# A residual written in two pieces, fewer unread products, and four transposes moved into the convolution layer's output projection

**Trace summary.** One profiled execution on the slowest core, in us unless ns is written; L12 is line 12 of the kernel. 1 busy time (PEld: TensorE's weight loads), 2 busy tenths in 40 slices (PEclk: granted clock), 3 DMA queues, 4 the chain that ended last, 5 costly groups with the idle time before them and its releaser, 6 DMA issues.

```text
span 2228.2 us, 43510 instructions
## 1 busy us (share of the span) xinstructions
PE 2176.5 (98%) x16324; PEld 1999.6 (90%) x16324; DVE 1507.0 (68%) x2455; ACT 1011.1 (45%) x1364; POOL 475.0 (21%) x514
## 2 busy tenths in 40 slices
PE   7999999999999999999999999999999999989999
PEld 7998779989899888799899977899799999769999
DVE  7884878847688667688588748788465455645553
ACT  4334555544455442555443345555443343444442
POOL 3220005500145232055122200155023100101330
PEclk9999999999999999999999999999999999889999
DMA  5555135564555643255645550355545555104554
GB/s 182 185 183 188 58 118 172 188 212 157 194 170 184 202 155 121 69 179 182 208 160 184 189 189 20 129 183 189 198 151 169 177 163 179 39 1 151 184 184 141
DMA packets 299904, 350.28 MB, mean 157 GB/s; under 512 B 7588, under 2 KB 254950, under 8 KB 299814
## 3 DMA queue, kind: packets, MB, share of 16 engines
q1 hardware_dynamic: 298070, 347.05, 47.5%
q10 hardware_dynamic: 1360, 1.77, 0.2%
q0 software_dynamic: 384, 0.24, 0.0%
HBM read 346.35 MB, written 2.68 MB: 157 GB/s over the span
## 4 chain that ended last, share of the span: by engine, by line
PE 90%; DVE 4%; ACT 3%; DMA 2%; issue 1%; ACTq 0%; SPq 0%; DVEq 0%
PE ps L2136 25%; PE ps L2138 25%; PE ps L2137 25%; PE ps L2498 2%; PE ps L2469 1%; PE ps L2445 1%; PE ps L2456 1%; ACT w_hi L1138 1%; DVE w_lo L1557 1%; PE ps L2230 1%; PE ps L2225 1%; PE ps L2226 1%; PE ps L953 1%; DMA raw<-in_ffn_w_in_dram 1%; DMA raw<-in_sc_w_in_dram 1%
## 5 line engine op out<-in xcount | busy, mean ns | idle before, releaser
L1557 DVE TENSOR_TENSOR w_lo<-raw,w_hi 128x2048 fp32r<-128x2048 f32 (+4 forms) x311 | 697.6, 2243 | 463.2 <-ACT w_hi L1138 463.1
L2136 PE MATMUL ps<-a_hi,w_hi 128*128 128x256 f32 (+1 forms) x3176 | 898.1, 283 | 5.3 <-DVE w_lo L1557 4.8
L2138 PE MATMUL ps<-a_hi,w_lo 128*128 128x256 f32 (+1 forms) x3176 | 897.1, 282 | 0.0
L2137 PE MATMUL ps<-a_lo,w_hi 128*128 128x256 f32 (+1 forms) x3176 | 897.0, 282 | 0.0
L1138 ACT CAST w_hi<-raw 128x2048 fp32r<-128x2048 f32 (+3 forms) x319 | 589.9, 1849 | 562.6 <-PE ps L2138 528.2
L2136 PEld LDWEIGHTS ps<-a_hi,w_hi 128*128 128x128 f32 x3176 | 600.3, 189 | 7.9 <-DVE w_lo L1557 5.1
L2138 PEld LDWEIGHTS ps<-a_hi,w_lo 128*128 128x128 f32 x3176 | 600.9, 189 | 0.0
L2137 PEld LDWEIGHTS ps<-a_lo,w_hi 128*128 128x128 f32 x3176 | 597.7, 188 | 0.1
L2046 POOL TENSOR_TENSOR hs<-sg,cv 128x256 f32<-128x256 f32 x88 | 67.4, 766 | 676.9 <-DVE cv L1882 676.9
L2053 POOL CAST hid_hi<-hs 128x256 f32 (+3 forms) x132 | 135.8, 1029 | 324.2 <-DVE hs L1928 309.9
L2138 PE MATMUL ps<-w_hi,hid_lo 128*128 128x512 f32 x480 | 189.8, 395 | 0.0
(11 more groups left out here) (339 smaller groups left out, 2755.5 us busy)
## 6 DMA issues: line engine op xcount, KB each, us to landing
raw<-in_ffn_w_in_dram SPq DMA_DIRECT2D x88, 1024.0 KB, 5.1
raw<-in_attn_w_qkv_dram SPq DMA_DIRECT2D x71, 1024.0 KB, 5.0
raw<-in_ffn_w_out_dram SPq DMA_DIRECT2D x32, 1024.0 KB, 5.0
raw<-in_ffn_w_gate_dram SPq DMA_DIRECT2D x22, 1024.0 KB, 5.1
raw<-in_ffn_w_up_dram SPq DMA_DIRECT2D x22, 1024.0 KB, 5.1
raw<-in_ffn_w_down_dram SPq DMA_DIRECT2D x16, 896.0 KB, 4.7
raw<-in_sc_w_in_dram SPq DMA_DIRECT2D x12, 1024.0 KB, 5.4
raw<-in_ffn_w_out_dram SPq DMA_DIRECT2D x16, 768.0 KB, 4.3
```

What stands on the lines that cost most here:

```text
L1557: dve.tensor_tensor(o, src, hi.bitcast(F32), ALU.subtract).then_inc(lo_ready, 1)
L2136: pe.matmul(o, wh, xh, start=start, stop=False)
L2137: pe.matmul(o, wh, xl, start=False, stop=False)
L2138: return pe.matmul(o, wl, xh, start=False, stop=stop)
```

**Starting point.**

| What | Value |
|---|---|
| Median of the runs | 2230.7 us |
| Profiled execution, its own time | 2230.04 us |
| Its span in the profile | 2228.2 us |
| PE busy | 2176.5 us (98%) |
| DVE busy | 1507.0 us (68%) |
| ACT busy | 1011.1 us (45%) |
| PE's share of the chain that ended last | 90% |
| Mean granted clock of TensorE | 0.987 of full |

**Task.**

```python
def conformer_conv_mixer(x, w_pw1, b_pw1, w_dw, b_dw, ln_g, ln_b, w_pw2, b_pw2):
    a, g = jnp.split(x @ w_pw1 + b_pw1, 2, axis=-1)
    h = a * jax.nn.sigmoid(g)
    h = causal_dwconv(h, w_dw) + b_dw
    h = jax.nn.silu(layer_norm(h, ln_g, ln_b))
    return h @ w_pw2 + b_pw2

for i in range(DEPTH):                       # in first_block
    a = rms_norm(h, mix_norm_pre[i])
    m = ...                                  # the mixer of this layer
    h = h + rms_norm(m, mix_norm_post[i])
    f = conv_ffn(rms_norm(h, ffn_norm_pre[i]), ffn_w_in[i], ffn_w_conv[i], ffn_w_out[i])
    h = h + rms_norm(f, ffn_norm_post[i])
```

**Patch.** Three things. DVE writes residual chunk 1 in two pieces, columns 0 to 127 and 128 to 511, the first counted on a semaphore of its own, and PE's transpose of block 0 waits for that piece alone, that of block 1 for the whole chunk. The unread products between the transposes of the first and the second token half fall from three to one. In the convolution layer the unread products fall from 14 to 5, and the transposes back of blocks 4 to 7 are issued within the output projection's first tile, one block behind each of its first four products. (Two waits that blocks 2 and 3 had on the same semaphore become one.)

```diff
+            def residual_first(post):
+
+                dve.wait_ge(out_gained, 4 * post + 2)
+                for at, end in ((0, P), (P, 512)):
+                    op = dve.scalar_tensor_tensor(out=h_chunk(1)[:, at:end], in0=gained[1][:, at:end], scalar=orstd[:, 1:2],
+                                                  in1=h_chunk(1)[:, at:end], op0=ALU.mult, op1=ALU.add)
+                    op.then_inc(h_ready if at else h_first, 1)
...
                     factor(1)
-                    residual(B["post"], 1)
+                    residual_first(B["post"])
                     residual(B["post"], 2)
...
+            def turn_back(k):
+
+                for t in range(2):
+                    mm = pe.transpose(ps[:, (0, 2, 1, 3)[k % 4], t * P:(t + 1) * P], xn[:, t, k * P:(k + 1) * P], ident[:])
+                mm.then_inc(cc_back, 1)
...
                         if n:
-                            keep_on(3)
-                            pe.wait_ge(h_ready, h0 + 2)
+                            keep_on(1)
+                            pe.wait_ge(h_first, pre.base["post"])
                         for k in range(2):
+                            if n and k == 1:
+                                pe.wait_ge(h_ready, h0 + 2)
                             turn_tokens(k, 1).then_inc(turned, 1)
...
                                 mm = mm3(out_chunk(n), hid_hi[:, k0 + k, c], hid_lo[:, k0 + k, c], wh[:, k, :], wl[:, k, :],
                                          k0 + k == 0 and ph.bias is None, k0 + k == kf - 1)
+                                if ph.prior.kind == "cc_mid" and j == 0 and t == 0:
+                                    pe.wait_ge(cc_silu, k + 1)
+                                    turn_back(k + 4)
...
-                    for _ in range(14):
+                    for _ in range(5):
                         pe.matmul(ps[:, 4, :], identb[:], maskb[:, 0:512], start=True, stop=True)
...
-                    for k in range(KD):
-                        pe.wait_ge(cc_norm, 4 if k >= 4 else 2)
-                        if k >= 4:
-                            pe.wait_ge(cc_silu, k - 3)
-                        elif k >= 2:
-                            pe.wait_ge(cc_norm, 4)
-                        for t in range(2):
-                            mm = pe.transpose(ps[:, (0, 2, 1, 3)[k % 4], t * P:(t + 1) * P], xn[:, t, k * P:(k + 1) * P], ident[:])
-                        mm.then_inc(cc_back, 1)
+                    for k in range(4):
+                        pe.wait_ge(cc_norm, 4 if k >= 2 else 2)
+                        turn_back(k)
```

More of the change, by code:

```diff
@@ L441, in build @@
         hot_landed = sem("hot_landed")
+        h_first = sem("h_first")
         raw_first = sem("raw_first")
```

**After the run.** Change in run time: -0.36%.

| Comparison | Changed kernel | Kernel before | Ratio, 95% interval |
|---|---|---|---|
| First | 2219.61 us (2217.95 to 2223.03, 6 runs) | 2230.34 us (2227.11 to 2233.0, 6 runs) | 0.9964, 0.9951 to 0.9976 |
| Repeated later | 2221.91 us (2219.85 to 2227.2, 9 runs) | 2226.71 us (2222.02 to 2234.62, 19 runs) | 0.9979, 0.9970 to 0.9989 |

The kernel became faster: by 8.0 us by the first ratio (5.4 to 10.9), by 4.7 us by the second (2.4 to 6.7). The quotient of the medians is 0.9952 in the first row and 0.9978 in the second; the ratios are given as measured, and only the second one is close to its medians' quotient. The profiled execution of the first comparison took 2217.95 us, its span is 2216.1 us, 12.1 less than before's.

The account below looks back on a forecast made before the run. The prediction took PE, 98% busy, to bound the kernel. From 2230.7 us it subtracted 3.6 us for the convolution layer and 1.0 us for the hand-overs, giving 2226.1 us, with a range of 2223.3 to 2229.0.

Parts of the forecast that it names:

- the base of 2230.7 us: Whole kernel: the time before the change, 2230.7 us, from which the booked gains were subtracted.
- the convolution layer: Fewer unread products and moved transposes start the projection 4 us earlier; 3.6 us booked, from 2.5 to 4.7.
- the hand-overs: Eight hand-overs: the first a_lo no longer waits 0.33 us for a_hi; 0.1 to 0.2 us each, about 1.0 us.
- Silu and the unread products: Convolution layer: nine products fewer end the bias near 900.5, so Silu starts near 900.8 instead of 902.68.
- The moved transposes: Projection start: it waits for its first low part, not the eighth transpose, starting near 902.3 instead of 906.31.
- the pace of the first four blocks: Projection start: ACT's 0.9 us a block paces the first four products, which hides the four moved transposes.
- The clock: Projection start: even chance that the clock falls again; gain 2.5 us if it falls, 4.7 if not.
- the dropped unread products stood beside the wait and give nothing more: Hand-overs: removing unread products between the transposes adds no gain beyond ending the first a_lo's wait.
- The cost of the split: Hand-overs: writing the residual chunk in two pieces adds one DVE instruction, about 0.15 us.
- The way to slower: Six hand-overs: two fillers fewer let the clock fall, 1.7 us each, giving 2236.3 us; slower by over 0.2%: 0.06.

**Why the prediction missed.**

The forecast was 2226.1 us, within 2223.3 to 2229.0: 4.6 us less than a kernel before of 2230.7. The changed kernel took 2219.61 us, and 2221.91 when it was measured again, both below the range. The direction was right. The steps that failed are three: the base of 2230.7 us was taken as exact, the convolution layer was booked with 3.6 us where the traces show 2.1, and the hand-overs with 1.0 us where they show 2.4. The last two misses go opposite ways, so that the booked 4.6 us and the 4.5 us that the traces show agree by luck.

**The main cause of the gain** is that PE no longer comes late with transposes that other engines wait for. In the convolution layer nine unread products fewer bring Silu 1.87 us forward (from the convolution's last sum to the first Silu 5.76 us instead of 7.63), and with these nine alone taken out nearly all of the projection's gain is there. In the last six of the eight hand-overs (numbered in order of time; 5 is the one behind the convolution layer) the earlier transpose of the first block gives 2.4 us in sum (59.6 us instead of 62.0, counted from the first residual of each). The four moved transposes give 0.24 us. That makes 4.5 us that traces of several kernels show, and the repeated comparison measured 4.7 us (2.4 to 6.7).

**The base of the sum.** The sum was taken off 2230.7 us, the median of three runs, as if that were exact. Later the same kernel took 2227.2 us in 33 runs and 2226.71 us in 19, with single runs from 2222.02 to 2234.62. Taken off 2226.71, the same 4.6 us give 2222.1, beside the 2221.91 measured again. The first comparison's 8.0 us is 3.3 more than the repeated one's, and 3.5 more than the traced 4.5. What the profiles of that comparison differ by beyond the change is visible: the first input landed 1.3 us sooner, a weight transfer in front of hand-over 4 kept ACT 0.2 us instead of 1.7, PE had no 1.1 us of waiting for a weight tile behind hand-over 5, and the clock did not fall at the projection (1.6 us). The first three don't go with the change: in the second profile of the changed kernel PE waited 3.8 us for the first input, in that with the convolution part alone ACT waited 1.6 us for the weight transfer, and behind hand-over 5 no other profile took as long as the first one before (182.8 us, the others 181.3 to 182.0), those with the old hand-overs or the old convolution layer among them. For the clock it is less sure: it stayed up in two of three executions of the old convolution layer and in all three of the changed one.

Most of the spread between runs goes with the mean granted clock: in 33 runs of the kernel before, those at 0.985 took 2228.6 us in the median and those at 0.987 took 2225.1. That doesn't explain the first comparison: the first profiled run of the kernel before took 2230.04 us at 0.987, where eight later runs at 0.987 took 2223.4 to 2226.7. At 0.987 in the repeated comparison, three runs of each, the medians are 2225.45 and 2221.54, 3.9 us apart. Why the medians of the first six runs lie as far apart as they do isn't settled: the traces name single events, and on which chip the first comparison ran isn't on record (the two later rounds ran on two chips). A range of 2.8 us below the forecast was too narrow for six runs whose values spread by 5 to 6 us.

**Silu and the unread products.** The forecast that nine products fewer end the bias near 900.5 and let Silu start some 1.9 us sooner was right: 1.87 us with these alone.

**The moved transposes.** The prediction had the projection start "near 902.3 where it started at 906.31, 4 us earlier", 1.9 us of it from Silu and the rest from the moved transposes, and set nothing against that but the pace of the first four blocks. The start did come sooner (1.61 us behind the first Silu instead of 3.63), but with this part alone 0.24 us was left at the projection's end. Four blocks take 0.91 to 0.93 us instead of 0.69 each, which gives back 0.9 us, and PE then waits for the low part of the third weight slab (0.93 us between two starts where 0.23 is the rule, 0.7 us lost): 1.6 of the 1.8 us that went. That slab is made by ACT and DVE behind the eighth block, so the end of Silu, not its transposes, sets it. The prediction named the blocks' pace but followed no engine beyond the fourth block: the wait for the third slab is the term it lacks.

**The clock.** The prediction gave an even chance that the clock would fall at the projection's start, and booked 3.6 us between 2.5 with a fall and 4.7 without. It stayed up, in this profile and in six further ones, among them two with the old order and the same instructions. So for this case the prediction had 4.7 us, and between the two profiles it was 3.76, close to the booked 3.6 by luck; 1.6 of it is the fall in the profile before, which the old order doesn't bring each time, and the change is worth 2.1 us. TensorE: Matmul & The Clock Gate in the Trainium skill says in its part 1 that the number of slow matmuls at a kernel's start differs from run to run of one kernel. The traces agree that runs of one kernel differ, and here in the middle of one: 0.64 in one execution, 1.00 in two others at the same instructions.

**The hand-overs.** The prediction booked 1.0 us for eight, 0.1 to 0.2 us each; the last six alone give 2.4 us. The step that failed is "the dropped unread products stood beside the wait and give nothing more". It was read from one hand-over, the one behind the convolution layer, where the split alone indeed gives all (0.28 us, as in hand-over 7). There DVE starts chunk 1 of the residual 2.0 us after chunk 0. In hand-overs 3, 4, 6 and 8 it starts it 0.86 us after chunk 0, so that three unread products end after the first piece is there. With the split alone hand-overs 3, 4 and 6 gained nothing, with one product 0.35 us each. The last, 272 columns wide, gains 0.75 us, 0.3 of it with the split alone. The cost of the split was sized right: one DVE instruction more took 0.14 us. VectorE: DVE Perf Modes in the Trainium skill, in its section on the TRN2 errata, speaks of a fixed extra time for each instruction whose source is in SBUF; this row agrees in that a second piece costs time though no column is added. For hand-overs 1 and 2, where bias-table products stand between, no gain is shown. Hand-over 1 took 11.31 us before, 12.0 after with a fall of the clock in it, and 12.1 in the kernel with only nine unread products fewer, which had such a fall as well (13.4 with the moved transposes alone, where the fall lasted twice as long); hand-over 2 took 11.7 to 12.1 us with either order.

**The way to slower.** The price of a fall was put at 1.7 us for each of the six hand-overs that run unread products. With fewer of them the clock fell in none of these six, in any of the three profiles with one product.

**What to carry to other kernels.**

Work that only keeps an engine busy is free as long as it ends before what that engine waits for; count its end against the wait at each place where it stands, since one place may have slack and the next not. Before booking an earlier start, follow it to the next resource that meets the same stream: here 2 us of earlier start became 0.24 us, as the blocks came at a slower pace and the next weights were bound to the end of Silu. And for a change worth a few us of 2,200, cut the same stretch out of the traces of several kernels; two profiles' difference and medians of three or six runs carry events as large as the effect. A stretch repeats best when it starts at an instruction behind the last thing that varies: the sum of the six old hand-overs spread by 0.5 us from their last squares and by 0.02 us from their first residuals.

**What the runs showed of the hardware.**

- The granted clock at one and the same stretch of instructions was 0.64 in one execution (1.2 GHz in a part of it, else 2.4) and 1.00 in two others, though what PE did just ahead was the same: it was busy for 2.42 of the last 3.98 us, in the execution with the fall and in one without. The cost was 1.6 us.
- In 33 runs of the kernel before, those with a mean granted clock of 0.985 took 2228.6 us in the median, those with 0.987 took 2225.1.
- One 128x512 f32 residual written as 128 and 384 columns took DVE 0.80 us to the next instruction, where one piece took 0.66.
- The stretch from the convolution's last sum to the first Silu repeated to 0.01 us (7.63 in four profiles, 5.76 or 5.77 in four), while whole spans of the same kernel differed by 2.9 us. The local measure is far sharper than the total.
